# Channel-major host layout for mem, x, norm gains and conv weights, in a two-block transformer kernel

### What is the reference?

```python
def rms_norm(x, w):
    xf = x.astype(jnp.float32)
    y = xf * lax.rsqrt(jnp.mean(xf * xf, axis=-1, keepdims=True) + EPS)
    return (y * w.astype(jnp.float32)).astype(x.dtype)
...
h = rmsnorm(x, g_mix[i])
proj = h @ w_in[i]                         # (256, 2048) @ (2048, 14336)
...                                        # two attentions, gates, w_mix_out, FFN, PLE
mem_n = rms_norm(mem, mem_norm_w)
...                                        # even layer: convs, SSD; odd layer: latent attention
k = (mem_n @ w_mk).reshape(b_, -1, MEM_HEADS, MEM_HEAD_DIM)   # in either layer
v = (mem_n @ w_mv).reshape(b_, -1, MEM_HEADS, MEM_HEAD_DIM)
```

### What was edited?

The host now also passes `mem` and `x` transposed (`mem_cols`, `x_cols`, [128, 16, 256]) and the gains and conv weights with channels on partitions (`gain_cols`, `conv_cols`). The row forms of `mem` and `x` are still loaded, for the sums of squares alone. SyncE loads `mem_cols` in five pieces between the first four weight units, GpSimd loads `x_cols` in four pieces. ScalarE and VectorE form `mem_t` and `x_t` from these pieces in SBUF, beside the units, instead of from PSUM. The transposes at the start and behind the blocks of stage `mem` are gone, as are those of gains and conv weights; the small loads of the conv weights, `rowb`, `inv`, `positions` and `p` are issued later. Hunks that only renumber the waits on `pe_once` and `small_in` are left out.

```diff
@@ -139,6 +139,8 @@
     qkv = [place(f"qkv{s}", [P, TH, 3, HD], F32, T0 + 3 * K * s if s < 2 else WD + 76 * K + 3 * K * (s - 2))
            for s in range(4)]
     qk_t = [place(f"qk_t{s}", [P, 2 * TOK], F32, T0 + 6 * K + 2 * K * s) for s in range(2)]
+    mem_c = place("mem_c", [P, 16, TOK], F32, T0)
+    x_c = [place(f"x_c{n}", [P, 4, TOK], F32, T0 + (16 + 4 * n) * K if n < 3 else T0) for n in range(4)]
     H3 = 3 * P
     kinds = ("sb", "ca")
     z = {k: place(f"z_{k}", [P, H3], F32, T0 + 10 * K + 1536 * n) for n, k in enumerate(kinds)}
@@ -261,6 +263,9 @@
     tile_ready = sem("tile_ready")
     tile_moved = [sem(f"tile_moved{s}") for s in range(2)]
     xin_landed = [sem(f"xin_landed{s}") for s in range(2)]
+    MEM_C = ((0, 1), (1, 2), (2, 4), (4, 6), (6, 8))
+    mem_in = [sem(f"mem_in{n}") for n in range(3)]
+    x_in = sem("x_in")
     turned = sem("turned")
     turn_hi = sem("turn_hi")
     turn_lo = sem("turn_lo")
@@ -352,9 +357,19 @@
             sp.dma_start(raw[:, u.slot, :], stream[bass.ds(u.times(1), 1), :, :].rearrange("a p n -> p (a n)"))\
               .then_inc(raw_landed[u.slot], 16)
-        with sp.Fori(0, N_UNITS // RING) as i:
+        def load_mem_c(n):
+            w = slice(2 * MEM_C[n][0], 2 * MEM_C[n][1])
+            if n >= 3:
+                sp.wait_ge(mem_in[n % 3], 16)
+            sp.dma_start(mem_c[:, w, :], io["mem_cols"][:, w, :]).then_inc(mem_in[n % 3], 16)
+
+        load_mem_c(0)
+        for u in range(RING):
+            load(At(u))
+            load_mem_c(u + 1)
+        with sp.Fori(0, N_UNITS // RING - 1) as i:
             for s in range(RING):
-                load(At(s, i, RING))
+                load(At(RING + s, i, RING))
         for u in range(N_UNITS // RING * RING, N_UNITS):
             load(At(u))
@@ -378,14 +393,7 @@
             for s in range(2):
                 pool.wait_ge(tile_moved[s], 16 * (count + 1))
-        pool.dma_start(tile[0][0:122, 0, 0:P], io["gain_rows"]).then_inc(tile_moved[0], 16)
-        pool.dma_start(tile[1][0:8, 0, 0:N_REL], io["rel_bias"]).then_inc(tile_moved[1], 16)
-        pool.dma_start(junk[0:120, 0:P], io["rows2"]).then_inc(small_in, 16)
-        pool.dma_start(junk[0:24, P:2 * P], io["rows3"]).then_inc(small_in, 16)
-        pool.dma_start(rowb[:, :], io["rowb"].partition_broadcast(P)).then_inc(small_in, 16)
-        pool.dma_start(inv[:, :], io["inv"].partition_broadcast(P)).then_inc(small_in, 16)
-        pool.dma_start(posi[:, :], io["positions"]).then_inc(small_in, 16)
-        pool.dma_start(pl_row[:, :, :], halves(io["p"])).then_inc(late_in, 16)
+        pool.dma_start(gain[:, 0:122], io["gain_cols"]).then_inc(tile_moved[0], 16)
         pool.memset(ident[:, :], 0.0).then_inc(zeroed, 1)
         pool.memset(past[:, :], 0.0).then_inc(zeroed, 1)
         pool.memset(expo[:, :], -0.5).then_inc(zeroed, 1)
@@ -393,9 +401,14 @@
         pool.affine_select(out=ident[:, :], in_=ident[:, :], compare_op=ALU.not_equal, fill=1.0, base=0,
                            pattern=[[-1, P]], channel_multiplier=1).then_inc(const_ready, 1)
         mem_v, x_v, dx_v = halves(io["mem"]), halves(io["x"]), [halves(a) for a in d_x]
-        for b in range(4):
-            free = [(turned, 2 * b - 2), (squared, b - 1)] if b >= 2 else []
-            load_tile(mem_v, At(b), b % 2, free)
+        pool.dma_start(tile[1][0:8, 0, 0:N_REL], io["rel_bias"]).then_inc(tile_moved[1], 16)
+        pool.wait_ge(raw_landed[0], 16)
+        for b in range(2):
+            load_tile(mem_v, At(b), b % 2, [])
+        pool.dma_start(col2[:, :], io["conv_cols"]).then_inc(small_in, 16)
+        pool.dma_start(rowb[:, :], io["rowb"].partition_broadcast(P)).then_inc(small_in, 16)
+        pool.dma_start(inv[:, :], io["inv"].partition_broadcast(P)).then_inc(small_in, 16)
+        pool.dma_start(posi[:, :], io["positions"]).then_inc(small_in, 16)
         pool.memset(tri[:, :], 1.0).then_inc(mask_ready, 1)
         pool.wait_ge(mask_ready, 1)
         pool.affine_select(out=tri[:, :], in_=tri[:, :], compare_op=ALU.is_ge, fill=0.0, base=0,
@@ -412,9 +425,18 @@
             pool.tensor_tensor(rstd[:, 2 * r:2 * r + 2], mean[:, 2 * r:2 * r + 2], expo[:, :], ALU.pow)\
                 .then_inc(rstd_ready, 1)
+        for b in range(2, 4):
+            load_tile(mem_v, At(b), b % 2, [(squared, b - 1)])
+        for n in range(4):
+            if n:
+                pool.wait_ge(x_in, 16 * n)
+            if n == 3:
+                pool.wait_ge(turn_lo, 2 * TURN["mem"] + 2 + 2)
+            pool.dma_start(x_c[n][:, :, :], io["x_cols"][:, 4 * n:4 * n + 4, :]).then_inc(x_in, 16)
         norm(0)
         for b in range(2):
-            load_tile(x_v, At(b), b, [(turned, 2 * b + 6), (squared, b + 3)])
+            load_tile(x_v, At(b), b, [(squared, b + 3)])
+        pool.dma_start(pl_row[:, :, :], halves(io["p"])).then_inc(late_in, 16)
         pool.wait_ge(e_built, 3)
         pool.dma_start(d_e[:, 0:H3], e_rows[:, :]).then_inc(e_out, 16)
@@ -431,7 +453,7 @@
         for b in range(4):
             store_tile(halves(d_mem), At(b), b % 2, sums_out, B0["mem"] + b + 3)
             if b < 2:
-                load_tile(x_v, At(b + 2), b, [(turned, 2 * b + 10), (squared, b + 5)])
+                load_tile(x_v, At(b + 2), b, [(squared, b + 5)])
         norm(1)
         din_v = halves(d_in)
         with pool.Fori(0, 5) as i:
@@ -702,23 +724,13 @@
         pe.sem_inc(at_scores, 2)
         pe.sem_inc(at_y_ps, 2)
         pe.sem_inc(l_y_ps, 2)
+        pe.sem_inc(turned, 16)
+        for b in range(4):
+            pe.wait_ge(sums_out, B0["mem"] + b + 1)
+            for k in range(8):
+                pe.wait_ge(turn_lo, 2 * TURN["mem"] + 2 + k + 1)
+                unit(At(U0["mem"] + 8 * b + k), mem_t, UCH * k, b % 2, k == 0, k == 7)
         pe.wait_ge(const_ready, 1)
-        pe.wait_ge(tile_moved[0], 16)
-        nc.tensor.transpose(ps_s[:, 0:122], tile[0][0:122, 0, 0:P], ident[0:122, 0:122]).then_inc(pe_once, 1)
-        pe.wait_ge(small_in, 80)
-        nc.tensor.transpose(ps_y[:, 0:120], junk[0:120, 0:P], ident[0:120, 0:120])
-        nc.tensor.transpose(ps_y[:, 120:144], junk[0:24, P:2 * P], ident[0:24, 0:24]).then_inc(pe_once, 1)
-        for b in range(4):
-            turn_tile(At(TURN["mem"] + b), xin[b % 2], xin_landed[b % 2], 16 * (b // 2 + 1))
-
-
-        with pe.Fori(0, 2) as i:
-            for b in range(2):
-                pe.wait_ge(sums_out, blk("mem", b, i).times(1, 1))
-                for k in range(8):
-                    source(TURN["mem"], k)
-                    unit(At(U0["mem"] + 8 * b + k, i, 16), mem_t, UCH * k, b, k == 0, k == 7)
-                turn_tile(At(TURN["x"] + b, i, 2), xin[b], xin_landed[b], At(LOADED["x"], i, 1).times(16, 16))
         with pe.Fori(0, 6) as i:
@@ -1188,28 +1200,54 @@
         act.sem_inc(at_qk, 1)
         act.sem_inc(m_qk, 1)
-        act.wait_ge(pe_once, 1)
-        nc.scalar.activation(gain[:, 0:122], ps_s[:, 0:122], ACT.Copy).then_inc(act_once, 1)
-        act.wait_ge(pe_once, 2)
-
-        nc.scalar.activation(col2[:, 0:24], ps_y[:, 0:24], ACT.Copy)
-        nc.scalar.activation(col2[:, 24:144], ps_y[:, 24:144], ACT.Copy, scale=0.5).then_inc(act_once, 1)
-        act.wait_ge(act_once, 2)
+        def high_cols(dst, src, chunk, g):
+
+            for c in range(2):
+                last = nc.scalar.activation(dst[0][:, chunk + c, :], src[:, c, :], ACT.Copy,
+                                            scale=gain[:, g + chunk + c:g + chunk + c + 1])
+            last.then_inc(turn_hi, 1)
+
+        def mem_high(k):
+            for n, (first, _) in enumerate(MEM_C):
+                if k == first:
+                    act.wait_ge(mem_in[n % 3], 16 * (n // 3 + 1))
+            high_cols(mem_t, mem_c[:, 2 * k:2 * k + 2, :], 2 * k, 0)
+
+        def x_high(k):
+            act.wait_ge(x_in, 16 * (k // 2 + 1))
+            high_cols(x_t, x_c[k // 2][:, 2 * (k % 2):2 * (k % 2) + 2, :], 2 * k, 16)
+
+        def mem_out(b):
+            act.wait_ge(rstd_ready, 1)
+            act.wait_ge(e_built, 3)
+            scale_out(At(8 * b + 7), b % 2, 16 * (STORED["mem"] + b // 2 + 1), 0)
+
+        def beside_mem(b, k):
+            if b == 0 and k + LEAD < 8:
+                mem_high(k + LEAD)
+            if (b, k) in ((0, 3), (0, 4), (1, 0), (1, 1)):
+                n = ((0, 3), (0, 4), (1, 0), (1, 1)).index((b, k))
+                act.wait_ge(xin_landed[n % 2], 16 * (n // 2 + 1))
+                square(xin[n % 2], 0, At(n), n or None)
+            if (b, k) == (1, 4):
+                mem_out(0)
+            if b in (1, 2) and k % 2 == 1:
+                x_high(4 * (b - 1) + k // 2)
+            if (b, k) in ((2, 2), (2, 4), (3, 2), (3, 4)):
+                n = ((2, 2), (2, 4), (3, 2), (3, 4)).index((b, k))
+                act.wait_ge(xin_landed[n % 2], 16 * (LOADED["x"] + n // 2 + 1))
+                square(xin[n % 2], 8, At(n), 4 + n)
+
+        act.wait_ge(tile_moved[0], 16)
         for u in range(LEAD):
```

(72 more changed lines are left out.)

### Where does the old version spend its time?

The page is one execution under the profiler, slowest core; times in us unless marked ns, Lnnn a source line. Parts: engine busy times, 40 slices in busy tenths (PEclk is TensorE's granted clock), DMA queues, the critical chain, the costliest instruction groups (busy, mean ns, idle before and its releaser), DMA issues. The chain is left out here.

```text
span 2795.7 us, 37117 instructions
## 1 busy us (share of the span) xinstructions
PE 2732.3 (98%) x12582; PEld 2263.8 (81%) x12582; DVE 1530.1 (55%) x1864; ACT 1348.7 (48%) x1777; POOL 196.8 (7%) x282
## 2 busy tenths in 40 slices
PE   7999999999999999999999999999998999999997
PEld 5888888888888888888888878888777889887786
DVE  4544455556555555554454654436776655556654
ACT  5544455654444444444444544435554445554443
POOL 2000011100000000000000011000000000121100
PEclk9999999999999999999999999989999999999999
DMA  7666666666665555555656766647556756684464
GB/s 257 220 218 220 217 223 211 200 233 217 221 200 188 188 189 183 197 188 204 218 201 214 238 205 216 212 160 242 201 189 206 245 203 211 239 275 162 158 211 158
DMA packets 160091, 582.73 MB, mean 208 GB/s; under 512 B 18806, under 2 KB 18867, under 8 KB 159233
## 3 DMA queue, kind: packets, MB, share of 16 engines
q1 hardware_dynamic: 132768, 483.45, 51.5%
q0 software_dynamic: 27232, 98.05, 10.5%
HBM read 539.44 MB, written 43.56 MB: 209 GB/s over the span
## 5 line engine op out<-in xcount | busy, mean ns | idle before, releaser
L1578 DVE TENSOR_TENSOR w_lo<-raw,w_hi 128x1024 fp32r<-128x1024 f32 x922 | 1123.8, 1224 | 972.3 <-ACT w_hi L1145 965.4
L1145 ACT ACTIVATE w_hi<-raw 128x1024 fp32r<-128x1024 f32 x922 | 968.4, 1059 | 944.9 <-PE acc L680 907.9
L678 PE MATMUL acc<-w_hi,x_t_hi 128*128 128x512 f32 (+1 forms) x2400 | 955.6, 398 | 1.0 <-DVE w_lo L1578 0.8
L680 PE MATMUL acc<-w_hi,x_t_lo 128*128 128x512 f32 (+1 forms) x2400 | 936.3, 390 | 0.0
L679 PE MATMUL acc<-w_lo,x_t_hi 128*128 128x512 f32 (+1 forms) x2400 | 935.5, 390 | 0.0
L678 PEld LDWEIGHTS acc<-w_hi,x_t_hi 128*128 128x128 f32 x2400 | 453.2, 189 | 95.9 <-issue 5.2
L680 PEld LDWEIGHTS acc<-w_hi,x_t_lo 128*128 128x128 f32 x2400 | 452.5, 189 | 93.9
L679 PEld LDWEIGHTS acc<-w_lo,x_t_hi 128*128 128x128 f32 x2400 | 453.4, 189 | 90.2 <-issue 1.9
L678 PE MATMUL acc<-w_hi,ff_t_hi 128*128 128x512 f32 x352 | 137.3, 390 | 0.0
L680 PE MATMUL acc<-w_hi,ff_t_lo 128*128 128x512 f32 x352 | 137.0, 389 | 0.0
L679 PE MATMUL acc<-w_lo,ff_t_hi 128*128 128x512 f32 x352 | 136.9, 389 | 0.0
(11 more groups left out here) (378 smaller groups left out, 2639.4 us busy)
## 6 DMA issues: line engine op xcount, KB each, us to landing
raw<-stream SPq DMA_DIRECT2D x922, 512.0 KB, 4.0
d_in<-tile POOLq DMA_DIRECT2D x20, 512.0 KB, 3.5
d_ev<-tile POOLq DMA_DIRECT2D x20, 512.0 KB, 3.7
d_x<-tile POOLq DMA_DIRECT2D x16, 512.0 KB, 3.9
xin<-d_x POOLq DMA_DIRECT2D x16, 512.0 KB, 7.3
qkv<-d_in POOLq DMA_DIRECT2D x32, 192.0 KB, 3.6
xin<-x POOLq DMA_DIRECT2D x8, 512.0 KB, 6.5
gates<-d_in POOLq DMA_DIRECT2D x8, 512.0 KB, 5.6
```

The source lines that it names most:

```text
L678: nc.tensor.matmul(out, a_hi, w_hi[:, s, w], start=first and c == 0, stop=False)
L680: mm = nc.tensor.matmul(out, a_lo, w_hi[:, s, w], start=False, stop=last and c == UCH - 1)
L1145: nc.scalar.activation(w_hi[:, u.slot, :], raw[:, u.slot, :], ACT.Copy).then_inc(hi_ready, 1)
L1578: nc.vector.tensor_tensor(w_lo[:, s, :], raw[:, s, :], w_hi[:, s, :].bitcast(F32), ALU.subtract).then_inc(lo_ready, 1)
```

### What were the times without the change?

| | |
|---|---|
| median of 3 runs | 2797.73 us (2793.82 to 2798.75) |
| span of the profiled execution | 2795.7 us |
| PE (TensorE matmul) busy | 2732.3 us, 98% |
| DVE (VectorE) busy | 1530.1 us, 55% |
| ACT (ScalarE) busy | 1348.7 us, 48% |
| POOL (GpSimd) busy | 196.8 us, 7% |
| DMA | 582.73 MB, mean 208 GB/s |
| weight stream `raw<-stream` | 922 loads of 512 KB, median 4.0 us from issue to landing |

### What happened to the run time?

Change in run time: -0.36%.

The changed kernel takes 2786.64 us (median of 6 runs, 2785.63 to 2789.08) against 2797.4 us for the kernel before (6 runs, 2793.82 to 2798.75). The ratio is 0.9964, with a 95% interval of 0.9954 to 0.9974: 10.8 us faster, about half of the 20 us that were forecast, and outside the range of 2771 to 2786.

The account below looks back on a forecast made before the run. The prediction took the kernel as bound by TensorE, busy for 98% of the span, except at its start. It summed -19 - 3 + 2 = -20 us to 2777.5 us, range 2771 to 2786.

Parts of the forecast that it names:

- the first product comes at about 9.5 us, 19 us earlier: Kernel start: with the transposes out of the path, the first weight-unit product begins at about 9.5 us, taking 19 us off.
- each of the four seams loses a turn of 0.79 us: Four seams in stage mem: each loses a turn of 0.79 us (51.66 to 52.45), 3 us together.
- the half-speed phase at the start lasts 1 to 2 us more: First products, at 0.63 us each until about 31 us before: without transposes ahead, this phase may last 1 to 2 us more.
- 1 to 2 us of waits on transfers in the first eight units: First eight units: 7 MB at 249 GB/s take about 28 us, so 1 to 2 us of waits were allowed.
- The rival, that the pieces of `mem` come late and give back the whole gain: First units: each waits some 3 us for its mem piece, giving back the whole 22 us, leaving about 2798 us.
- ScalarE and VectorE have room for the new work beside each unit: Beside each weight unit: ScalarE and VectorE have room for the new work; no time was set for it.
- whatever the opening gains goes straight to the end: After the opening: any loss or gain there reaches the end, since what follows is paced by TensorE, not by a date.
- The sum itself: Whole kernel: -19 - 3 + 2 = -20 us.
- the two allowances of 1 to 2 us each: Opening: 1 to 2 us for a longer half-speed phase and 1 to 2 us for waits on transfers.
- The tally of transfers: First eight units: 4 MB of weights, 2 MB of mem columns and 1 MB of mem rows, about 28 us at 249 GB/s.

### Why 10.8 us came of the 20 us that were forecast

The main cause of the measured outcome: the transposes left the start, and the first product of a weight unit begins at 9.21 us instead of 28.62 us, 19.4 us earlier; 9.0 us of that and of the smaller gains were lost again in two stops of TensorE in the first stage and the half speed behind the second, because GpSimd came to a small norm computation and to a store too late. With these two (and the row loads of `x` that go with the stores) moved ahead in GpSimd's order and nothing else changed, the kernel took 2775.2 us instead of 2786.6 us.

- Step "the first product comes at about 9.5 us, 19 us earlier": right (9.21 us, 19.4 us).
- Step "each of the four seams loses a turn of 0.79 us" (the eight transposes that stood behind each block of eight weight units): right; the matmuls run on from block to block, 3.2 us.
- Step "the half-speed phase at the start lasts 1 to 2 us more": right. The first 12 products start 0.43 us apart on average (5.14 us in all), where 0.23 us each is usual at the full clock of 2.4 GHz, a loss of 2.4 us; in the kernel before 6 products lost 1.25 us. This is 1.2 us more. The Trainium skill, "TensorE: Matmul & The Clock Gate", section "Wait — 56ns, not 53.3ns?", gives 426.7 ns from start to start for 512 columns at the lower clock and 215.7 ns at the higher; this trace agrees on the first (0.43 us) and shows 0.227 us for the second in these fp32r products, and the measurement decides.
- Step "1 to 2 us of waits on transfers in the first eight units": did not happen. ScalarE waited for weights, 3.1 us once at 17 us, but always while TensorE still had split units; between 9.2 and 52 us TensorE lost less than 0.2 us beside the half speed. The rival, that the pieces of `mem` come late and give back the whole gain, did not happen either: once the first piece was there, ScalarE waited 0.2 us in all for one.
- Step "ScalarE and VectorE have room for the new work beside each unit": right on busy time and wrong as a conclusion; this is the step that failed. ScalarE works in order. It stopped 6.5 us for `rstd` and 11.2 us for the buffer of a stored block, with the weight units behind it, and TensorE ran dry for 1.8 and 5.7 us and then ran 7 products at half speed (1.2 GHz), 1.5 us more. The sum had no term for these 9.0 us, and waits that it did price, on transfers, were not the ones that came.
- Step "whatever the opening gains goes straight to the end": right but for two waits late in the kernel, see below.
- The sum itself: the two allowances of 1 to 2 us each make 2 to 4 us together, and it took 2. The tally of transfers has 1 MB of `mem` rows in the first eight units, where the trace has all four row tiles, 2 MB, issued by 27.9 us. Neither decided the outcome.

The sum at the start of the second stage is -19.4 - 3.2 + 1.2 + 1.8 + 5.7 + 1.5 = -12.4 us, and the trace has it at 108.04 us instead of 120.47 us, 12.4 us earlier. Without the last three terms it would be 21.4 us. The medians of the whole runs differ by 10.8 us, the two profiled executions by 9.4 us. Most of what is missing lies in two later waits of TensorE, on a transfer and behind VectorE: 10.9 us in the profile before and 13.7 us in the one after, and anything from 9.6 to 14.0 us over the profiles of six kernels. Without these two waits the part from the second stage to the end took 2664.2 to 2664.8 us in all six. Whether the change lengthens these waits was not settled.

Why GpSimd was late. Its queue held, in this order: four column pieces of `x`, each waiting for the one before (7.9, 5.2 and 6.1 us); the power for the norm of `mem`; a chain of three dependent transfers that builds the attention bias (52.8 to 84.9 us); the store of the first product block. The bias is not needed in this stage. In the kernel before the same chain ran from 33.3 to 62.7 us and the store was issued at 63.65 us; the block that needs the buffer was finished at 97 us. In the changed kernel that block is finished at 79 us, and the store is issued at 85.86 us, 22 us later than before: 19.6 us because the chain begins later, 2.7 us because it takes longer.

Each link was tried. With only the norm moved ahead, the first stop vanished and the second grew from 5.6 to 7.9 us, and the kernel took 2787.8 us: the first stop alone is worth nothing while the store decides. With only the stores (and the row loads of `x` beside them) moved ahead of the waits for the bias, the second stop vanished and the kernel took 2778.4 us. With both it took 2775.2 us, and no stop of TensorE was left between 15 and 110 us beyond 0.3 us at one product. Most of this is the store: the 3.3 us between the last two times are not clear of the noise, and in the profiles the second stage began 1.5 us earlier. The Trainium skill, "Perfetto Trace Analysis", section "Tensor Engine Instruction (MATMUL, LD_WEIGHTS)", says that ScalarE, VectorE and GpSimd take their instructions strictly in the order of issue; this case agrees: the store that stood behind an unrelated bias until 85.86 us went out at 61.31 us once it stood ahead.

The rival was that 4 MB more of loads crowd the weights out. They do land later (6.3 us after issue instead of 4.5 us over the first 110 us), but with both moves the DMA engines were 97% busy at 350 GB/s from 50 to 100 us and TensorE was busy for all 50 us. Crowding is real as a second effect: with the four pieces of `x` issued without waits between them, and so in flight at once, the weights landed after 9.0 us instead of 6.2 us between 28 and 48 us, the mean of squares came 2.8 us later, and the kernel gained only 1.9 us (2784.8 us, not clear of the noise) of the 5.5 us that the removed waits promised. The Trainium skill, "DMA: Bandwidth & Descriptors", section "Specifications", gives 435 GB/s as the ceiling of the fabric between a core's DMA engines and SBUF. The 350 GB/s over 50 us stay below it, and so do the 398 GB/s of the changed kernel from 10 to 20 us; single slices of half a microsecond read up to 442 GB/s.

### What carries over to other kernels?

When work is taken off the start of a pipelined kernel, everything that follows moves ahead, but only if each in-order queue can follow: list what each queue waits for between the new start and the first thing the consumer needs from it, with its date before and after, and put stores that free buffers ahead of waits for data that is needed later. Room in busy time on an engine says nothing about whether its next instruction may start. And of two stops in a row, removing the first gains nothing while the date of the second is set elsewhere.

### What did the runs show of the hardware that was not expected?

The half-speed phase of TensorE behind a stop was longer behind longer stops: none behind 1.8 us, 6 products behind 4.4 us, 7 behind 5.7 us and 13 behind 8.1 us (usual spacing taken off), which cost 0, 1.3, 1.5 and 2.7 us. So a long stop is dearer than its length. These are single traces, and at the start of the kernel the same phase took 11 to 13 products in five kernels whose first product came within 0.7 us of one another, so one or two products more or less say little. (The counts behind the stops leave out the product during which the clock rose, those at the start include it.) And 16 DMA engines at a share of 97% for 50 us, with weights landing after a median of 7.5 us in the first 110 us, still fed this kernel without a stop of TensorE. A ring of four slots, each of which lasts TensorE 2.72 us, covers about 10.9 us, which would explain it; other ring sizes were not tried.
